# Deferring the head layer norm and its transposes across steps in a hybrid pooling and mLSTM layer

## The chip, the cores and the metric

One Trainium2 chip, all 8 of its cores. Each core runs the same program on its own share of the batch: two prompt sequences of 2048 tokens and four sample sequences of 32 tokens. The metric is device time in microseconds (us) of the slowest core. Engines are called PE (TensorE matmul), DVE (VectorE), ACT (ScalarE), POOL (GpSimd) and SP (SyncE); each takes its instructions from a queue of its own.

## The reference, cut to what matters

The layer normalises the tokens, projects them once, and splits the result into a pooling branch (4 groups of 256 channels) and an mLSTM branch (4 heads of 256). Per head and chunk of tokens the mLSTM branch computes

```
S   = einsum('bhtd,bhsd->bhts', q, k) * D
num = einsum('bhts,bhsd->bhtd', S, v) + decay0[..., None] * einsum('bhtk,bhkv->bhtv', q, C0)
h   = num / max(|nq|, exp(-m))
C   = dL * C0 + einsum('bhs,bhsk,bhsv->bhkv', wL, k, v)
...
hm  = head_layernorm(h) * g_head          # mean and variance over the 256 channels of a head
y_m = hm * sigmoid(o) * silu(zm)
```

The chunks of a sequence follow each other through C. Both branches are concatenated, projected by `w_out`, gated, added to x and normalised.

## The kernel before, in words

A core's tokens are worked in five blocks: four of 1024 prompt tokens (two per sequence) and one of 128 sample tokens. In a block, after the norm and the gates, the work is a list of steps: for i = 0 to 3, pooling group i for each half (`tg`) of 512 tokens, then head i for each half: P0 P0 H0 H0 P1 P1 H1 H1 ... H3 H3. The sample block has one half. Each step has an input projection (`pool_inproj`, 4 chunks, or `head_inproj`, 8 chunks; a chunk is 8 matmuls of 512 columns) and a dependent part (`pool_dep`, `head_dep`). `interleave` writes the queues: one piece of the dependent part of this step, then two chunks of the projection of the next step, in turn until both are empty. So a head step followed by the other half of the head has chunks behind all four of its rounds; one followed by a pooling step has chunks behind its first two rounds only; the last head step of a block has none. The first two chunks of a head projection (q) and of a pooling projection (x) are copied out of PSUM by DVE, all others by ACT. When `head_inproj` is through, POOL multiplies the two gates (`gm`), one instruction.

A round of `head_dep` (four per step, j = 0 to 3) issues in this order: the score matmuls S into bank 4 and DVE's `PT`; ACT's scaled copy `Cbf` of the state; `kv_ops(j+1)`, the 8 matmuls that project k and v of the next round, with their copies `kw` (DVE) and `vaug` (ACT); three matmuls for num (the first reads `PT`) into bank 5; two for the state; the transposes of round j-1 (`emit_tr`, from `hn`) with two DVE instructions that write `ycatT`; two DVE instructions that update `Call`; and then the layer norm of this round: six small DVE instructions on `stt`, a power on POOL, and DVE's `hn`, which reads bank 5 for the last time. The transposes of round 3 are issued when the step ends.

Banks 0 to 3 are handed out in turn by `nb()`, to chunks, `kv_ops` and transposes alike. Whoever reads a bank holds it until the read is done: the next matmul into it waits for that read. Weights of later steps are loaded by DMAs that POOL issues (`load_head_w`, `load_wout_b`), written into POOL's queue right after the second half of a head step. `pool_dep` runs its window sums as additions on POOL (`yv`), then DVE's `pooledT`, then the `wpool` matmuls.

Of the kernel before, what the change touches and what calls it, by code (L numbers as in the profile page):

```python
# [204 lines left out]
def build(mb_limit=None, dbg=False, stop=99):  # L205
# [33 lines left out]
    with st:  # L239
# [332 lines left out]
        def pool_dep(mb, g, tg, ntg):  # L572
# [9 lines left out]
            Ltot = 15 + T  # L582
            for f in range(2):
# [24 lines left out]
            for dcl in range(2):  # L608
                bk, rb = nb()
                for ccl in range(2):  # L610
                    fw.op("pe", MM(bk[:, 0:N], wpool[:, g, ccl, dcl * 128:(dcl + 1) * 128], pooledT[par][:, ccl, 0:N],
                                   start=(ccl == 0), stop=(ccl == 1)), reads=[r_wpool, r_pooled[par]], writes=[rb])
                fw.op("dve", STT(ycatT[:, 2 * g + dcl, cs], bk[:, 0:N], vecT[:, 2 * g + dcl, 1:2], szp[par][:, dcl, 0:N], ALU.mult, ALU.mult),
                      reads=[rb, r_vecT, r_szp[par]], writes=[r_yc[i] for i in range(tg * N // 128, ((tg + 1) * N + 127) // 128)])
                yield
# [51 lines left out]
        ccount = [0]  # L667

        def head_dep(mb, h, tg, ntg):
# [8 lines left out]
            pending = []  # L678
# [16 lines left out]

            kv_ops(0)
            for j in range(npt):
# [16 lines left out]
                if j + 1 < npt:  # L714
                    kv_ops(j + 1)
                fw.op("pe", MM(banks[5][0:M, 0:257], PT[cc][0:M, 0:M], vaug[cc][0:M, :], start=True, stop=False),
                      reads=[r_PT[cc], r_va[cc]], writes=[r_bk[5]])
                for dc in range(2):
                    fw.op("pe", MM(banks[5][0:M, 0:257], qT[par][:, dc, lc], Cbf[:, dc, :], start=False, stop=(dc == 1)),
                          reads=[r_qT[par], r_Cbf], writes=[r_bk[5]])  # L720
# [3 lines left out]
                while pending:  # L724
                    pending.pop(0)()
                for dc in range(2):
                    fw.op("dve", STT(Call[:, cidx, dc, :], Call[:, cidx, dc, :], dl, banks[6 + dc][:, 0:257], ALU.mult, ALU.add),
                          reads=[r_C[cidx], r_dLbc, r_bk[6 + dc]], writes=[r_C[cidx]])
                t = stt[cc]
                rt = r_stt[cc]  # L730
                fw.op("dve", lambda e, t=t, M=M: e.bn_stats(out=t[0:M, 0:6], in_=banks[5][0:M, 0:256]), reads=[r_bk[5]], writes=[rt])  # L731
                fw.op("dve", lambda e, t=t, M=M: e.bn_aggr(out=t[0:M, 6:8], in_=t[0:M, 0:6]), reads=[rt], writes=[rt])
                fw.op("dve", CP(t[0:M, 8:9], banks[5][0:M, 256:257]), reads=[r_bk[5]], writes=[rt])
                fw.op("dve", TT(t[0:M, 9:10], t[0:M, 8:9], t[0:M, 8:9], ALU.mult), reads=[rt], writes=[rt])
                fw.op("dve", TT(t[0:M, 10:11], t[0:M, 9:10], fl2, ALU.max), reads=[rt, r_tms], writes=[rt])
                fw.op("dve", STT(t[0:M, 11:12], t[0:M, 10:11], EPS, t[0:M, 7:8], ALU.mult, ALU.add), reads=[rt], writes=[rt])
                fw.op("pool", TT(t[0:M, 12:13], t[0:M, 11:12], mhalf[0:M, 0:1], ALU.pow), reads=[rt, r_mhalf], writes=[rt])
                fw.op("dve", TSC(hn[cc][0:M, :], banks[5][0:M, 0:256], t[0:M, 6:7], t[0:M, 12:13], ALU.subtract, ALU.mult),
                      reads=[r_bk[5], rt], writes=[r_hn[cc]])
                def emit_tr(cc=cc, M=M, cols=cols, lc=lc, c0=c0):  # L740
# [9 lines left out]
                pending.append(emit_tr)  # L750
# [7 lines left out]
            yield  # L758
            while pending:
                pending.pop(0)()  # L760
# [83 lines left out]
        for mi, mb in enumerate(mbs):  # L844
# [23 lines left out]
            for si_, (kind, i, tg) in enumerate(steps):  # L868
# [4 lines left out]
                if tg == ntg - 1:  # L873
# [95 lines left out]
```

How the kernel before makes its waits and increments, by code:

```python
            def run(e, handle):  # L112
                seen = {}
                def wait(o):
                    s, v = tok(o)
                    if seen.get(id(s), 0) >= v:
                        return
                    seen[id(s)] = v
                    handle.wait_ge(s, v)
                for o in self.ops[e]:
                    mx = {}
                    for d in o.deps:
                        s_, v_ = tok(d)
                        if v_ > mx.get(id(s_), (None, 0))[1]:
                            mx[id(s_)] = (s_, v_)
                    for s_, v_ in mx.values():
                        if seen.get(id(s_), 0) >= v_:
                            continue
                        seen[id(s_)] = v_
                        handle.wait_ge(s_, v_)
                    ins = o.fn(handle)
                    if o.dma_sem is not None:
                        ins.then_inc(dsem[o.dma_sem[0]], 16)
                    elif o.signal:
                        ins.then_inc(esem[e], 1)
                if e == "sp":
                    for o in final_wait_ops:
                        wait(o)
```

## Time and profile before

| what | value |
|---|---|
| median of 3 runs | 2390.25 us (2388.29 to 2394.08) |
| the profiled execution, its own time | 2394.97 us |
| span of its slowest core (first to last instruction) | 2393.4 us |
| PE busy | 1612.7 us, 67% of the span |
| DVE busy | 1030.0 us, 43% |
| ACT busy | 653.2 us, 27% |
| POOL busy | 541.8 us, 23% |
| mean granted TensorE clock | 0.859 of 2.4 GHz |

The times of the rows are us from the start of the span. A row of the timeline gives start, length, engine, line, operation, output and inputs, how many instructions are merged, and in brackets how long the engine had been idle and which work ended that. Most matmuls go through one helper line, so rows are told apart by the names of their tiles.

### The profile page before, as it was taken

Reading aid. Unit: us, or ns where it says so; the run is one execution under the profiler, and the core shown is the slowest. Engines: PE = TensorE matmul, PEld = TensorE weight load, DVE = VectorE, ACT = ScalarE, POOL = GpSimd, SP = SyncE. Lnnn points to the kernel's source line nnn. Section 1 sums busy time; section 2 is a strip of 40 time slices with the busy share of each in tenths; the row PEclk is TensorE's granted clock in tenths of the full one; section 3 lists DMA queues with packets and bytes.
Section 4 is the critical chain, followed back from the end, with each engine's and each line's share of the span. In section 5 each row is a group of like instructions: output and inputs, shape, how many; then the busy total and the mean of one; then the engine's idle time right before and its main releaser. Section 6 shows DMA issues by size and latency. Waiting matters only on the chain.

```text
span 2393.4 us, 27739 instructions; the slowest of 8 cores (2375.4 to 2393.4 us)
## 1 busy us (share of the span) xinstructions
PE 1612.7 (67%) x8304; PEld 816.5 (34%) x8304; DVE 1030.0 (43%) x2692; ACT 653.2 (27%) x1109; POOL 541.8 (23%) x642
## 2 busy tenths in 40 slices
PE   2349778668797687576976876878877748552323
PEld 2334333334443343234433433343333323431221
DVE  0024554455454554454555545635445446232113
ACT  0533223126332232163322322623213212110100
POOL 2022322311213314012132241121331410221010
PEclk9979889889798898787988988979989979576666
DMA  9274323325926136359352142591632823975784
GB/s 128 64 98 53 45 24 39 71 36 159 123 37 67 8 42 62 24 172 129 47 58 28 21 81 27 167 131 20 67 25 25 76 40 106 148 63 72 73 91 44
DMA packets 228955, 166.76 MB, mean 70 GB/s; under 512 B 17688, under 2 KB 215936, under 8 KB 228808
## 3 DMA queue, kind: packets, MB, share of 16 engines
q0 software_dynamic: 191280, 101.22, 39.6%
q1 hardware_dynamic: 37528, 63.77, 11.0%
q8 instruction: 69, 1.13, 0.2%
q14 instruction: 78, 0.64, 0.1%
HBM read 242.18 MB, written 23.99 MB: 111 GB/s over the span
## 4 chain that ended last, share of the span: by engine, by line
PE 40%; DVE 16%; DMA 13%; issue 11%; POOL 9%; ACT 8%; DVEq 1%; SPq 1%; ACTq 0%; POOLq 0%
PE ps L164 38%; DMA sb_Call<-st_C 6%; ACT sb_hT L172 5%; POOL sb_yv L176 5%; DVE sb_Call L186 4%; ACT sb_xhatn L172 3%; DMA sb_hslot<-w_ada 2%; DMA sb_xsn<-x 2%; POOL sb_stt L176 2%; PE ps L168 2%; DVE sb_stt L731 1%; DVE sb_ycatT L186 1%; DVE sb_stt L176 1%; DVE sb_PT L186 1%; DVEq L132 1%
## 5 line engine op out<-in xcount | busy, mean ns | idle before, releaser
L164 PE MATMUL ps<-sb_hT,sb_hslot 128*128 128x512 bf16 (+1 forms) x2304 | 493.8, 372 | 1.1 <-ACT sb_so L172 0.8
L164 PEld LDWEIGHTS ps<-sb_hT,sb_hslot 128*128 128x128 bf16 x2304 | 224.0, 103 | 235.8 <-issue 13.5
L176 POOL TENSOR_TENSOR sb_stt<-sb_stt,sb_mhalf 128x1 f32<-128x1 f32 (+1 forms) x144 | 79.0, 548 | 952.8 <-DVE sb_stt L186 947.3
L164 PE MATMUL ps<-sb_hslot,sb_hT 128*128 128x512 bf16 (+1 forms) x1152 | 276.3, 385 | 1.7 <-ACT sb_pstage L172 1.7
L164 PE MATMUL ps<-sb_hT,sb_pslot 128*128 128x512 bf16 (+1 forms) x1152 | 270.4, 399 | 0.0
L164 PE MATMUL ps<-sb_vaug,sb_PT 128*128 128x257 bf16 (+1 forms) x144 | 41.8, 290 | 315.3 <-DVE sb_PT L186 207.5
L186 DVE SCALAR_TENSOR_TENSOR sb_Call<-sb_Call,sb_dLbc,ps 128x257 f32<-128x257 f32 x288 | 137.9, 479 | 129.2 <-PE ps L164 111.1
L172 ACT ACT_TABLE_LOAD x83 | 106.5, 1283 | 289.3 <-PE ps L164 270.8
L164 PEld LDWEIGHTS ps<-sb_hT,sb_pslot 128*128 128x128 bf16 x1152 | 118.6, 109 | 136.0 <-issue 41.1
L186 DVE SCALAR_TENSOR_TENSOR sb_ycatT<-ps,sb_vecT,sb_gm 128x128 bf16<-128x128 bf16 (+1 forms) x288 | 97.8, 340 | 144.6 <-PE ps L168 120.4
L172 ACT ACTIVATE sb_hT<-ps,sb_modT,sb_Amod 128x128 bf16<-128x128 bf16 (+1 forms) x288 | 129.3, 449 | 75.0 <-PE ps L168 50.9
L164 PEld LDWEIGHTS ps<-sb_hslot,sb_hT 128*128 128x128 bf16 (+1 forms) x1152 | 107.6, 99 | 111.9 <-issue 11.2
L172 ACT ACTIVATE sb_vaug<-ps 128x256 bf16<-128x256 f32 (+1 forms) x144 | 55.0, 382 | 328.1 <-DVE sb_kw L181 328.1
L181 DVE TENSOR_SCALAR sb_kw<-ps,sb_wLT 128x256 bf16<-128x256 f32 (+1 forms) x144 | 69.0, 479 | 169.5 <-PE ps L164 169.2
L164 PEld LDWEIGHTS ps<-sb_vaug,sb_PT 128*128 128x128 bf16 (+1 forms) x144 | 13.9, 97 | 360.5 <-issue 356.7
L164 PE MATMUL ps<-sb_pslot,sb_ycatT 128*128 128x512 bf16 x528 | 133.7, 411 | 0.9 <-DVE sb_ycatT L186 0.9
L182 DVE TENSOR_SCALAR sb_hn<-ps,sb_stt 128x256 bf16<-128x256 f32 (+1 forms) x144 | 78.1, 543 | 116.4 <-POOL sb_stt L176 116.4
L176 POOL TENSOR_TENSOR sb_yv<-sb_xpT 128x526 f32<-128x526 f32 (+1 forms) x72 | 79.6, 1105 | 214.4 <-DVE sb_xpT L190 159.2
L168 PE MATMUL ps<-sb_identb,sb_hn 128*128 128x128 bf16 (+1 forms) x288 | 43.3, 237 | 125.3 <-DVE sb_hn L182 125.3
L172 ACT ACTIVATE sb_Cbf<-sb_Call,sb_dLbc 128x514 bf16<-128x514 f32 x144 | 103.6, 719 | 75.1 <-DVE sb_Call L186 71.4
L164 PE MATMUL ps<-sb_hslot,sb_ycatT 128*128 128x512 bf16 x528 | 119.3, 379 | 3.1 <-ACT sb_hT L172 3.1
L176 POOL TENSOR_TENSOR sb_gm<-sb_gm,sb_so 128x1024 bf16<-128x1024 bf16 (+1 forms) x36 | 70.5, 1959 | 211.4 <-ACT sb_gm L172 211.4
(117 smaller groups left out, 2061.8 us busy)
## 6 DMA issues: line engine op xcount, KB each, us to landing
sb_hslot<-w_in POOLq DMA_DIRECT2D x100, 512.0 KB, 33.5
sb_pslot<-w_in POOLq DMA_DIRECT2D x40, 512.0 KB, 11.8
sb_xsn<-x SPq DMA_DIRECT2D x33, 512.0 KB, 4.5
sb_xpT<-x SPq DMA_DIRECT2D x33, 512.0 KB
y<-sb_yo SPq DMA_DIRECT2D x33, 512.0 KB, 3.2
sb_hslot<-w_out POOLq DMA_DIRECT2D x5, 2048.0 KB
sb_pslot<-w_out POOLq DMA_DIRECT2D x20, 512.0 KB, 15.0
sb_hslot<-w_ada POOLq DMA_DIRECT2D x12, 512.0 KB, 27.4
```

The lines of the kernel that those rows point to most:

```text
L132: handle.wait_ge(s_, v_)
L164: return lambda e: e.matmul(out, lhsT=lhsT, rhs=rhs, start=start, stop=stop)
L168: return lambda e: e.transpose(out=out, in_=in_, identity=ident)
L172: return lambda e: e.activation(out=out, in_=in_, func=func, **kw)
L176: return lambda e: e.tensor_tensor(out=out, in0=in0, in1=in1, op=op)
L181: return lambda e: e.tensor_scalar(out=out, in0=in0, scalar1=s1, scalar2=None, op0=op0)
L182: return lambda e: e.tensor_scalar(out=out, in0=in0, scalar1=s1, scalar2=s2, op0=op0, op1=op1)
L186: return lambda e: e.scalar_tensor_tensor(out=out, in0=in0, scalar=scalar, in1=in1, op0=op0, op1=op1)
L731: fw.op("dve", lambda e, t=t, M=M: e.bn_stats(out=t[0:M, 0:6], in_=banks[5][0:M, 0:256]), reads=[r_bk[5]], writes=[rt])
```

## The change

Two lists outlive the steps: `pend_ln` holds the layer norms, `pend_tr` the transposes. A layer norm is issued at the start of the next round (or of the next step, before its first `kv_ops`, or at the start of the next `pool_dep`). The transposes stay where they were within a step; those of round 3 go into round 0 of the next head step, or in front of the first `wpool` matmuls of the next pooling step. The eight instructions of a layer norm are the same, but read the new bank. num goes into a bank from `nb()` in place of bank 5. The empty piece at the end of `head_dep` is gone. Behind the last step of a block both lists are emptied.

```diff
@@ pool_dep
+            flush(pend_ln)
             for f in range(2):
...
             for dcl in range(2):
+                if dcl == 0:
+                    flush(pend_tr)
                 bk, rb = nb()
...
@@ build
+        pend_ln = []
+        pend_tr = []
+
+        def flush(lst):
+            while lst:
+                lst.pop(0)()
@@ head_dep
-            pending = []
...
+            flush(pend_ln)
             kv_ops(0)
             for j in range(npt):
...
+                flush(pend_ln)
                 for dc in range(2):
...
                 if j + 1 < npt:
                     kv_ops(j + 1)
-                fw.op("pe", MM(banks[5][0:M, 0:257], PT[cc][0:M, 0:M], vaug[cc][0:M, :], start=True, stop=False),
-                      reads=[r_PT[cc], r_va[cc]], writes=[r_bk[5]])
+                bkn, rbn = nb()
+                fw.op("pe", MM(bkn[0:M, 0:257], PT[cc][0:M, 0:M], vaug[cc][0:M, :], start=True, stop=False),
+                      reads=[r_PT[cc], r_va[cc]], writes=[rbn])
...
-                while pending:
-                    pending.pop(0)()
+                flush(pend_tr)
...
-                fw.op("dve", lambda e, t=t, M=M: e.bn_stats(out=t[0:M, 0:6], in_=banks[5][0:M, 0:256]), reads=[r_bk[5]], writes=[rt])
...
-                fw.op("dve", TSC(hn[cc][0:M, :], banks[5][0:M, 0:256], t[0:M, 6:7], t[0:M, 12:13], ALU.subtract, ALU.mult),
-                      reads=[r_bk[5], rt], writes=[r_hn[cc]])
+                def emit_ln(cc=cc, M=M, fl2=fl2, bkn=bkn, rbn=rbn):
...
+                    fw.op("dve", lambda e: e.bn_stats(out=t[0:M, 0:6], in_=bkn[0:M, 0:256]), reads=[rbn], writes=[rt])
...
+                    fw.op("pool", TT(t[0:M, 12:13], t[0:M, 11:12], mhalf[0:M, 0:1], ALU.pow), reads=[rt, r_mhalf], writes=[rt])
+                    fw.op("dve", TSC(hn[cc][0:M, :], bkn[0:M, 0:256], t[0:M, 6:7], t[0:M, 12:13], ALU.subtract, ALU.mult),
+                          reads=[rbn, rt], writes=[r_hn[cc]])
...
-                pending.append(emit_tr)
+                pend_ln.append(emit_ln)
+                pend_tr.append(emit_tr)
...
-            yield
-            while pending:
-                pending.pop(0)()
@@ behind the steps of a block
+            flush(pend_ln)
+            flush(pend_tr)
```

## Rows read from the trace of the kernel before

**Rows 1.** The page: engines along the chain that ended last.
```profile
PE 40%; DVE 16%; DMA 13%; issue 11%; POOL 9%; ACT 8%; DVEq 1%; SPq 1%; ACTq 0%; POOLq 0%
```

**Rows 2.** The waits, all steps: us in total, times, longest.
```profile
PE ps L164 <- DVE sb_PT L186: 207.5, 84, 5.7
...
PE ps L168 <- DVE sb_hn L182: 125.3, 36, 5.4
```

**Rows 3.** Timeline, block 0, head 2, first half, round 0 into round 1.
```profile
388.35 0.27 PE L164 MATMUL ps<-sb_vaug,sb_PT 128*128 128x257 bf16 x1
...
388.94 3.62 PE L164 MATMUL ps<-sb_hT,sb_hslot 128*128 128x512 bf16 x16
...
390.15 0.42 DVE L731 BATCH_NORM_STATS2 sb_stt<-ps 128x6 f32<-128x256 f32 x1
...
392.73 0.54 DVE L182 TENSOR_SCALAR sb_hn<-ps,sb_stt 128x256 bf16<-128x256 f32 x1 [0.81 <-POOL sb_stt L176]
...
394.04 0.69 DVE L190 CAST sb_qT<-ps 128x512 bf16<-128x512 f32 x1 [0.17 <-DVE sb_qT L190]
...
395.25 0.27 PE L164 MATMUL ps<-sb_vaug,sb_PT 128*128 128x257 bf16 x1 [0.86 <-DVE sb_PT L186]
```

**Rows 4.** Timeline, the same step, round 1 into rounds 2 and 3.
```profile
399.47 0.27 PE L164 MATMUL ps<-sb_qT,sb_kT 128*128 128x128 bf16 x2
...
400.56 0.54 DVE L182 TENSOR_SCALAR sb_hn<-ps,sb_stt 128x256 bf16<-128x256 f32 x1 [0.80 <-POOL sb_stt L176]
...
401.50 0.27 PE L164 MATMUL ps<-sb_vaug,sb_PT 128*128 128x257 bf16 x1
...
407.78 0.27 PE L164 MATMUL ps<-sb_vaug,sb_PT 128*128 128x257 bf16 x1 [1.87 <-DVE sb_PT L186]
```

**Rows 5.** Timeline, round 3 and the border to the second half.
```profile
408.46 3.62 PE L164 MATMUL ps<-sb_hT,sb_hslot 128*128 128x512 bf16 x16
...
412.99 0.55 DVE L182 TENSOR_SCALAR sb_hn<-ps,sb_stt 128x256 bf16<-128x256 f32 x1 [0.80 <-POOL sb_stt L176]
413.20 2.12 POOL L176 TENSOR_TENSOR sb_gm<-sb_gm,sb_so 128x1024 bf16<-128x1024 bf16 x1 [0.32 <-ACT sb_gm L172]
413.68 0.27 PE L168 MATMUL ps<-sb_identb,sb_hn 128*128 128x128 bf16 x2 [1.61 <-DVE sb_hn L182]
413.79 1.89 PE L164 MATMUL ps<-sb_hslot,sb_hT 128*128 128x512 bf16 x8
...
417.36 0.27 PE L164 MATMUL ps<-sb_vaug,sb_PT 128*128 128x257 bf16 x1
```

**Rows 6.** Timeline, second half, num of round 1.
```profile
424.75 0.27 PE L164 MATMUL ps<-sb_vaug,sb_PT 128*128 128x257 bf16 x1 [1.35 <-DVE sb_PT L186]
```

**Rows 7.** Timeline, borders from heads 1 and 2 to the pooling step.
```profile
352.16 0.55 POOL L176 TENSOR_TENSOR sb_stt<-sb_stt,sb_mhalf 128x1 f32<-128x1 f32 x1 [6.33 <-DVE sb_stt L186]
...
352.87 4.46 POOL L198 DMA_DIRECT2D sb_hslot<-w_in  x5 [0.16 <-issue]
353.51 0.37 PE L168 MATMUL ps<-sb_identb,sb_hn 128*128 128x128 bf16 x2 [5.06 <-DVE sb_hn L182]
...
357.31 1.11 POOL L176 TENSOR_TENSOR sb_yv<-sb_xpT 128x526 f32<-128x526 f32 x1
...
366.73 1.86 PE L164 MATMUL ps<-sb_pooledT,sb_wpool 128*128 128x512 bf16 x4 [3.74 <-DVE sb_pooledT L176]
...
443.49 1.23 POOL L198 DMA_DIRECT2D sb_hslot<-w_out  x1 [0.37 <-POOL sb_stt L176]
```

**Rows 8.** Stretches: length, busy PE, PEld, DVE, ACT, POOL, granted clock, DMA share, GB/s.
```profile
405.40:407.80 2.40, 0.53 (x5) 0.25 (x3) 1.12 (x4) 1.84 (x4) 0.55 (x1) 1.00 0.00 0
407.80:411.20 3.40, 3.40 (x20) 1.85 (x21) 2.10 (x6) 0.77 (x1) 0.00 (x0) 1.00 0.00 0
...
452.00:456.60 4.60, 0.57 (x3) 0.08 (x1) 2.10 (x5) 0.60 (x1) 3.37 (x3) 1.00 1.05 144
456.70:460.10 3.40, 2.98 (x8) 1.12 (x9) 1.68 (x3) 0.00 (x0) 2.70 (x3) 0.57 1.16 168
```

More of the change, by code:

```diff
@@ L715, in head_dep @@
                     kv_ops(j + 1)
-                fw.op("pe", MM(banks[5][0:M, 0:257], PT[cc][0:M, 0:M], vaug[cc][0:M, :], start=True, stop=False),
-                      reads=[r_PT[cc], r_va[cc]], writes=[r_bk[5]])
+                bkn, rbn = nb()
+                fw.op("pe", MM(bkn[0:M, 0:257], PT[cc][0:M, 0:M], vaug[cc][0:M, :], start=True, stop=False),
+                      reads=[r_PT[cc], r_va[cc]], writes=[rbn])
                 for dc in range(2):
-                    fw.op("pe", MM(banks[5][0:M, 0:257], qT[par][:, dc, lc], Cbf[:, dc, :], start=False, stop=(dc == 1)),
-                          reads=[r_qT[par], r_Cbf], writes=[r_bk[5]])
+                    fw.op("pe", MM(bkn[0:M, 0:257], qT[par][:, dc, lc], Cbf[:, dc, :], start=False, stop=(dc == 1)),
+                          reads=[r_qT[par], r_Cbf], writes=[rbn])
                 for dc in range(2):
@@ L728, in head_dep @@
                           reads=[r_C[cidx], r_dLbc, r_bk[6 + dc]], writes=[r_C[cidx]])
-                t = stt[cc]
-                rt = r_stt[cc]
-                fw.op("dve", lambda e, t=t, M=M: e.bn_stats(out=t[0:M, 0:6], in_=banks[5][0:M, 0:256]), reads=[r_bk[5]], writes=[rt])
-                fw.op("dve", lambda e, t=t, M=M: e.bn_aggr(out=t[0:M, 6:8], in_=t[0:M, 0:6]), reads=[rt], writes=[rt])
-                fw.op("dve", CP(t[0:M, 8:9], banks[5][0:M, 256:257]), reads=[r_bk[5]], writes=[rt])
@@ L734, in head_dep @@
[L734 to L737, printed above, removed]
-                fw.op("dve", TSC(hn[cc][0:M, :], banks[5][0:M, 0:256], t[0:M, 6:7], t[0:M, 12:13], ALU.subtract, ALU.mult),
-                      reads=[r_bk[5], rt], writes=[r_hn[cc]])
@@ L740, in emit_tr @@
-                def emit_tr(cc=cc, M=M, cols=cols, lc=lc, c0=c0):
+                def emit_ln(cc=cc, M=M, fl2=fl2, bkn=bkn, rbn=rbn):
+                    t = stt[cc]
+                    rt = r_stt[cc]
+                    fw.op("dve", lambda e: e.bn_stats(out=t[0:M, 0:6], in_=bkn[0:M, 0:256]), reads=[rbn], writes=[rt])
+                    fw.op("dve", lambda e: e.bn_aggr(out=t[0:M, 6:8], in_=t[0:M, 0:6]), reads=[rt], writes=[rt])
+                    fw.op("dve", CP(t[0:M, 8:9], bkn[0:M, 256:257]), reads=[rbn], writes=[rt])
+                    fw.op("dve", TT(t[0:M, 9:10], t[0:M, 8:9], t[0:M, 8:9], ALU.mult), reads=[rt], writes=[rt])
+                    fw.op("dve", TT(t[0:M, 10:11], t[0:M, 9:10], fl2, ALU.max), reads=[rt, r_tms], writes=[rt])
+                    fw.op("dve", STT(t[0:M, 11:12], t[0:M, 10:11], EPS, t[0:M, 7:8], ALU.mult, ALU.add), reads=[rt], writes=[rt])
+                    fw.op("pool", TT(t[0:M, 12:13], t[0:M, 11:12], mhalf[0:M, 0:1], ALU.pow), reads=[rt, r_mhalf], writes=[rt])
+                    fw.op("dve", TSC(hn[cc][0:M, :], bkn[0:M, 0:256], t[0:M, 6:7], t[0:M, 12:13], ALU.subtract, ALU.mult),
+                          reads=[rbn, rt], writes=[r_hn[cc]])
@@ L741, in emit_tr @@
+                def emit_tr(cc=cc, M=M, cols=cols, lc=lc, c0=c0, h=h, par=par):
                     bk, rb = nb()
```

## The prediction

> **What bounds the kernel now.** I read the chain that ended last first: PE carries 40% of it, DVE 16%, POOL 9% [rows 1]. So PE sets the time only where nothing makes it wait, and the second view, the waits, says where it does. Two of PE's waits belong to the change: the first num matmul waits 207.5 us for `PT`, and the transposes wait 125.3 us, 36 times, for `hn` [rows 2]. The second is what the change aims at. The third view is the timeline of one head, to see what sets the pace of a round.
>
> Rounds 1 to 2 of a first half are in balance: num follows num by 6.25 us without idle [rows 3, 4]. Round 2 to 3 has no `kv_ops` behind it and still takes 6.28 us, with 1.87 us of idle PE [rows 4]: that is DVE's own chain (state update, layer norm, `PT`). So what hides the layer norm today is 16 chunk matmuls (3.62 us [rows 3]) and the 8 of `kv_ops`. DVE works in order, and `PT` of the next round stands behind the layer norm in both kernels: bank 5 never is what num waits for, and a second bank for num frees nothing.
>
> **What the change does, part by part.** No instruction is added or removed; order and banks change.
>
> *The bank.* A full round now asks `nb()` five times (k and v, num, transposes, two chunks) for four banks. `kv_ops(j+2)` is the fourth request behind num of round j, so it takes num's bank and must wait until `hn` of round j has read it. This holds for `kv_ops(3)` in every step with chunks, for `kv_ops(2)` where round 0 carries transposes of the step before (second halves), and for `kv_ops(0)` behind a first half, which waits for `hn` of round 3.
>
> *B, `kv_ops(3)`.* `hn` of round 1 ends at 400.56 + 0.54 = 401.10; a matmul follows `hn` by 0.14 us (413.68 behind 412.99 + 0.55) [rows 4, 5]. From the first `kv_ops` matmul to num are 1.7 us (two such groups and a score pair take 417.36 - 413.79 = 3.57 [rows 5]). num comes at 402.94 in place of 401.50: 1.44 us. It happens in 16 first halves and the 12 second halves of heads 0 to 2: 28 x 1.44 = 40 us. For the sample block's three such rounds I take the same: 4 us.
>
> *C, border from first to second half.* The projection generator writes `gm` into POOL's queue before the next step flushes the layer norm; so the power of round 3 now stands behind `gm`. `gm` runs 413.20 to 415.32 [rows 5]; the power (0.55 [rows 7]) ends at about 415.9, `hn` (0.55) at 416.55, `kv_ops(0)` starts at 416.7 and num at 416.7 + 3.57 = 420.3, against 417.36 [rows 5]. Loss 2.9 us, 16 times: 46 us. Before, the transposes waited there 1.61 us [rows 5]; this is inside the difference.
>
> *A, round 0 of a first half.* The layer norm is issued behind DVE's two copies of the next q. The second chunk ends at 388.94 + 3.62 = 392.56, its copy (0.69) at 393.3 [rows 3]. The layer norm lasts 3.12 us from its first instruction to the end of `hn` (390.15 to 393.27 [rows 3]), so `hn` starts at 395.9, and num follows the start of `hn` by 0.94 to 1.06 us [rows 4]: 396.9 in place of 395.25. Loss 1.6 us, 16 times: 26 us.
>
> *D, round 0 of a second half.* The same delay behind the two copies of x, and `kv_ops(2)` waits for the bank too. Counted from num (417.36): the second chunk ends after 4.3, its copy after 5.0, `hn` after 8.1, num of round 1 after 8.1 + 0.14 + 1.7 = 9.9; before it was 424.75 - 417.36 = 7.4 [rows 5, 6]. Loss 2.5 us, 12 times: 30 us. The four last head steps have no chunks and no such copies: nothing.
>
> *G, border to a pooling step.* Here the change gives. PE no longer stands 5.06 us before the transposes [rows 7]. But what the chain needs next is `pooledT`, behind POOL's additions: PE waits for it 3.74 us more at 366.73 [rows 7]. The additions stand behind the power in both kernels. What moves is the DMA issue: load_head_w and `load_wout_b` are now written ahead of the power, into time in which POOL waits anyway. The additions start behind the power, at 352.8 in place of 357.31 [rows 7]: 4.5 us, at heads 0 and 1; behind head 2 only the 1.23 us issue and 0.37 us of idle stand there, about 1.5 us [rows 7]. 8 x 4.5 + 4 x 1.5 = 42 us. The bounds are nothing and the full wait, 12 x 5.06 = 61; I take 42, since POOL's queue is what the rows show binding. The transposes at the end of a block and of the sample block's steps stay where they are or lie behind state loads: nothing. The moved transposes (two matmuls and two DVE writes of `ycatT`) pass chunks that PE has ready, and the first of DVE's work that waits for PE again; SP's queue, which carries the state's DMAs, keeps its order, as `Call` is updated where it was.
>
> *A rule to weigh.* By the rows, num waits for `PT` and not for its bank [rows 2, 4]. The Trainium skill's Perfetto Trace Analysis, section Matmuls, says that independent matmul groups should rotate through different PSUM banks, so that the copy out of one overlaps the matmuls of the next. By that rule the new bank for num would be a gain, and the sum would be that of the rival below. The row speaks against it here: what was free of the layer norm until now, k and v, becomes its successor in the bank.
>
> *The clock.* PE's new idle stretches are about 4.6 us at C (the last chunk ends at 408.46 + 3.62 = 412.1, `kv_ops(0)` starts at 416.7 [rows 5]), 3.8 us at D, 2.3 us at A and 1.5 us at B. Behind an idle 1.87 us the granted clock stays at 2.4 GHz (1.00); behind an idle 4.6 us it is 0.57 over 3.4 us, so mostly 1.2 GHz [rows 8], which costs dense work some 1.5 us. No row shows it for D's place; its cost is between nothing and 1.5 us. I take 1.6 us for each C (26), 1.1 for each D (13), 0.25 for each A (4), none for B, and 2 us per block (8) since PE will stand longer before `pooledT`: 51 us, an estimate from rows 8. The bounds: nothing, and 3.0 us (two such stretches) at all 28 C and D, 1.5 at all A, 8 at the pooling borders: 116.
>
> **Sum.** 40 + 4 + 46 + 26 + 30 - 42 = +104 us without the clock, +155 us with it. Against the profiled execution (2394.97, 1.6 us outside its 2393.4 us span) that is 2550; the median of the runs is 4.7 us lower, so 2390.25 + 155 = 2545 us, 6.5% slower.
>
> **The rivals.** (1) *The clock holds.* All waits as above, but idle stretches under 5 us cost nothing more: 2390 + 104 = 2494. For it: the clock after 1.87 us of idle; against it: the clock after 4.6 us [rows 8]. (2) *The clock falls at each stretch, and for longer:* 2390 + 104 + 116 = 2610. (3) *Faster: the banks come free in time.* One mechanism: `hn` of round j is done before PE reaches `kv_ops(j+2)`. Then B and its sample share vanish, C turns into the 1.61 us saved, and D keeps only the late copies (as A, 1.1 us by 12 = 13): -42 - 26 + 26 + 13 = -29, so 2361. It decides where `hn` ends by 399.6, when the score pair is issued (399.47); the row says 401.10 [rows 4], 1.5 us too late, and the change moves no work off DVE ahead of it. (4) *No change.* No one mechanism lands there: with G at its bound of 61, C halved, B gone and the clock at full speed it is still 2390 + 104 - 19 - 23 - 40 = 2412. It is what lies between rivals 1 and 3.
>
> **Chances and range.** The forecast, 2510 to 2580: 0.5. Rival 1 with its surroundings, 2470 to 2510: 0.2. Rival 2, 2580 and above: 0.18. Rival 3: 0.08. No change: 0.04. The range 2480 to 2620 leaves out rivals 3 and 4 and the edges of 1 and 2, some 2 in 10. A measurement of this kernel tells about 0.3% (7 us) from no change: faster 0.08, same 0.04, slower 0.88.
>
> **What the profile after will show.** The matmuls of `kv_ops` (`ps<-sb_hslot,sb_hT`) get a wait for `hn` or for its releaser, some 1.5 to 4.7 us, four times per first half and second half together; num's wait for `PT` shrinks to the rounds without `kv_ops`, plus A. `gm` runs before the power at each border between halves. The transposes' wait falls from 36 times to the four block ends and little more. POOL's additions follow the power by 0.1 us at borders to pooling. The forecast is wrong if `kv_ops` starts right behind the score pair, if the additions do not start earlier, or if the granted clock of head steps stays near 1.00 (then 2494).

## The result: 7.4% slower, 6.5% forecast

| | before | after |
|---|---|---|
| median of 10 runs each, us | 2394.04 | 2574.8 |
| ratio of after to before, 95% interval | | 1.074 (1.0705 to 1.0774) |
| profiled execution, us | 2394.97 | 2575.57 |
| span of its slowest core, us | 2393.4 | 2574.0 |
| mean granted clock, by core | 0.857 to 0.863 | 0.844 to 0.849 |

The forecast was 2545 us, 6.5% slower, with 2480 to 2620 as its range. In some executions of most kernels here, groups of cores are granted less clock and the time is some per cent longer; the ratios leave those out, and where too few others were left no ratio is given.

The profile page of after: busy time by engine, the chain that ended last, and from the groups of instructions the matmuls of `kv_ops` (busy time, mean ns | idle time ahead of them and what ended most of it).

```profile
PE 1681.0 (65%) x8304; PEld 837.3 (33%) x8304; DVE 1030.3 (40%) x2692; ACT 652.9 (25%) x1109; POOL 539.6 (21%) x642
...
PE 40%; DVE 17%; DMA 12%; issue 10%; POOL 9%; ACT 9%; SPq 1%; DVEq 1%; ACTq 0%; POOLq 0%
...
L164 PE MATMUL ps<-sb_hslot,sb_hT 128*128 128x512 bf16 (+1 forms) x1152 | 329.5, 440 | 168.0 <-DVE sb_hn L182 168.0
```

The counts are those of before; DVE, ACT and POOL are as busy as they were. The chain has hardly other shares [rows 1], so it does not point at the cause. The last line does: the `kv_ops` matmuls, which the change does not edit, now stand idle 168.0 us, all of it behind `hn`. The waits of after (us in total, times, longest) put it beside the others:

```profile
PE ps L164 <- DVE sb_PT L186: 201.8, 64, 5.7
...
PE ps L164 <- DVE sb_hn L182: 183.8, 71, 4.5
...
PE ps L168 <- DVE sb_hn L182: 25.2, 5, 5.3
```

Against [rows 2], the transposes' wait for `hn` fell from 36 times to 5 and gave back 100 us of idle PE. In its place stands a wait of matmuls for `hn`, 71 times and 183.8 us, that was not among the listed waits before. That is the change in two lines: a wait moved, from an operation with nothing urgent behind it to one with the next round behind it.

The timeline of the step shown before: block 0, head 2, first half, from num of round 0 to num of the second half's round 1 (start, duration, then in brackets the idle time and what ended it).

```profile
407.08 0.27 PE L164 MATMUL ps<-sb_vaug,sb_PT 128*128 128x257 bf16 x1
...
415.52 0.27 PE L164 MATMUL ps<-sb_vaug,sb_PT 128*128 128x257 bf16 x1 [2.39 <-DVE sb_PT L186]
...
420.73 0.54 DVE L182 TENSOR_SCALAR sb_hn<-ps,sb_stt 128x256 bf16<-128x256 f32 x1 [0.80 <-POOL sb_stt L176]
...
421.42 1.89 PE L164 MATMUL ps<-sb_hslot,sb_hT 128*128 128x512 bf16 x8 [1.50 <-DVE sb_hn L182]
...
423.14 0.27 PE L164 MATMUL ps<-sb_vaug,sb_PT 128*128 128x257 bf16 x1
...
429.29 0.27 PE L164 MATMUL ps<-sb_vaug,sb_PT 128*128 128x257 bf16 x1 [1.76 <-DVE sb_PT L186]
...
434.72 2.11 POOL L176 TENSOR_TENSOR sb_gm<-sb_gm,sb_so 128x1024 bf16<-128x1024 bf16 x1 [6.48 <-ACT sb_gm L172]
436.79 0.55 POOL L176 TENSOR_TENSOR sb_stt<-sb_stt,sb_mhalf 128x1 f32<-128x1 f32 x1
437.45 0.54 DVE L182 TENSOR_SCALAR sb_hn<-ps,sb_stt 128x256 bf16<-128x256 f32 x1 [3.73 <-POOL sb_stt L176]
438.14 3.37 PE L164 MATMUL ps<-sb_hslot,sb_hT 128*128 128x512 bf16 x8 [4.55 <-DVE sb_hn L182]
...
443.38 0.27 PE L164 MATMUL ps<-sb_vaug,sb_PT 128*128 128x257 bf16 x1
...
450.94 0.55 DVE L182 TENSOR_SCALAR sb_hn<-ps,sb_stt 128x256 bf16<-128x256 f32 x1 [0.80 <-POOL sb_stt L176]
451.63 3.21 PE L164 MATMUL ps<-sb_hslot,sb_hT 128*128 128x512 bf16 x8 [3.86 <-DVE sb_hn L182]
...
454.64 0.42 PE L164 MATMUL ps<-sb_vaug,sb_PT 128*128 128x257 bf16 x1
```

Read it from num to num, against [rows 3 to 6]: 8.44 us where it was 6.90 (step A); 7.62 where it was 6.25 (B); 6.15 where it was 6.28; 14.09 over the border where it was 9.58 (C); 11.26 where it was 7.39 (D). At C the order on POOL is plain to see: `gm`, then the power, then `hn`, then `kv_ops(0)`, each starting as the one before it ends. The first group of `kv_ops` behind that wait takes 3.37 us in place of 1.89, which the windows of the same core explain (length, busy us of PE, PEld, DVE, ACT and POOL with counts, granted clock, DMA):

```profile
435.00:438.10 3.10, 0.00 (x0) 0.00 (x0) 0.54 (x1) 0.00 (x0) 2.34 (x2) 1.00 0.00 0
438.10:441.50 3.40, 3.36 (x10) 1.35 (x11) 0.00 (x0) 0.00 (x0) 0.00 (x0) 0.54 0.00 0
441.50:444.90 3.40, 3.40 (x22) 1.84 (x20) 1.70 (x5) 1.38 (x3) 0.00 (x0) 0.96 0.00 0
```

Behind 4.55 us of idle the granted clock is 0.54 for 3.4 us (mostly 1.2 GHz), then 0.96 (2.4 GHz): 10 matmuls run in one stretch, 22 in the next.

The border from head 1 to its pooling step, where the change gives:

```profile
369.36 4.46 POOL L198 DMA_DIRECT2D sb_hslot<-w_in  x5 [0.16 <-issue]
...
375.58 0.56 POOL L176 TENSOR_TENSOR sb_stt<-sb_stt,sb_mhalf 128x1 f32<-128x1 f32 x1 [1.76 <-DVE sb_stt L186]
376.11 1.05 POOL L176 TENSOR_TENSOR sb_yv<-sb_xpT 128x526 f32<-128x526 f32 x1
...
385.46 1.86 PE L164 MATMUL ps<-sb_pooledT,sb_wpool 128*128 128x512 bf16 x4 [2.43 <-DVE sb_pooledT L176]
```

The loads are issued while POOL waits for the layer norm, and the additions start 0.53 us behind the start of the power, where it was 5.15 [rows 7].

Over all instances of a step, the mean distance from num to num against the forecast (core 1 of before, core 3 of after):

| step | times | before to after, us each | total, us | forecast, us |
|---|---|---|---|---|
| A, round 0, first half | 16 | 6.96 to 8.45 | +24 | 26 + 4 clock |
| B, round 1, first half | 16 | 6.19 to 7.77 | +25 | 23 |
| B, round 1, second half | 12 | 6.24 to 7.84 | +19 | 17 |
| C, border to second half | 16 | 9.62 to 14.23 | +74 | 46 + 26 clock |
| D, round 0, second half | 12 | 7.51 to 11.37 | +46 | 30 + 13 clock |
| G, borders to pooling | 12 | 37.29, 40.87, 42.39 to 34.28, 36.87, 40.76 (heads 0, 1, 2) | -34 | -42 + 8 clock |
| last head's second half | 4 | | +4 | 0 |
| sample block, its `kv_ops(3)` | 3 | 6.00 to 9.31 | +10 | 4 |
| sample block, from a step's last num to the next step's first | 3 | 61.4 to 66.9 | +16 | 0 |

They add up to 184 us; the spans differ by 181, and small terms of both signs are left out. Counted by blocks on the same two cores, from the first num of the first block to the first num of the sample block, the four prompt blocks take 2040.6 us in place of 1886.3: +154, where the forecast had 151. The sample block, from its first num to its last, takes 288.9 in place of 261.5: +27, where the forecast had 4. Of the 154 us, 59 are PE busy for longer with the same number of matmuls (1477.4 us against 1418.6), the price of the clock, and 95 are idle PE; the forecast had 51 and 100.

### The profile page after: what moved, and what is told of

It is laid out like the page before. It is cut to its first block, busy times and chain, and to the rows that moved or that the text cites. A ratio compares the mean times of both kernels' runs of the same rounds, so it can differ in the third digit from the quotient of the medians.

```text
span 2574.0 us, 27752 instructions; the slowest of 8 cores (2562.5 to 2574.0 us)
## 1 busy us (share of the span) xinstructions
PE 1681.0 (65%) x8304; PEld 837.3 (33%) x8304; DVE 1030.3 (40%) x2692; ACT 652.9 (25%) x1109; POOL 539.6 (21%) x642
## 4 chain that ended last, share of the span: by engine, by line
PE 40%; DVE 17%; DMA 12%; issue 10%; POOL 9%; ACT 9%; SPq 1%; DVEq 1%; ACTq 0%; POOLq 0%
PE ps L164 38%; DMA sb_Call<-st_C 6%; ACT sb_hT L172 4%; POOL sb_yv L176 4%; DVE sb_Call L186 4%; POOL sb_stt L176 3%; ACT sb_xhatn L172 3%; DMA sb_hslot<-w_ada 2%; DMA sb_xsn<-x 2%; DVE sb_stt L744 2%; PE ps L168 2%; DVE sb_stt L176 2%; DVE sb_ycatT L186 2%; DVE sb_hn L182 1%; POOL sb_gm L176 1%
## 5 line engine op out<-in xcount | busy, mean ns | idle before, releaser
L164 PE MATMUL ps<-sb_hT,sb_hslot 128*128 128x512 bf16 (+1 forms) x2304 | 509.9, 380 | 10.5 <-DVE sb_hn L182 9.0
L164 PE MATMUL ps<-sb_hslot,sb_hT 128*128 128x512 bf16 (+1 forms) x1152 | 329.5, 440 | 168.0 <-DVE sb_hn L182 168.0
L164 PE MATMUL ps<-sb_hT,sb_pslot 128*128 128x512 bf16 (+1 forms) x1152 | 262.0, 388 | 6.9 <-DVE sb_hn L182 6.9
L164 PE MATMUL ps<-sb_vaug,sb_PT 128*128 128x257 bf16 (+1 forms) x144 | 43.4, 301 | 338.9 <-DVE sb_PT L186 201.8
L164 PEld LDWEIGHTS ps<-sb_hslot,sb_hT 128*128 128x128 bf16 (+1 forms) x1152 | 117.8, 109 | 322.8 <-issue 245.7
L176 POOL TENSOR_TENSOR sb_yv<-sb_yv 128x524 f32<-128x524 f32 (+5 forms) x108 | 110.3, 1021 | 19.7 <-POOL sb_yv L176 3.4
```

The costliest lines, as they stand in the source:

```text
L164: return lambda e: e.matmul(out, lhsT=lhsT, rhs=rhs, start=start, stop=stop)
L176: return lambda e: e.tensor_tensor(out=out, in0=in0, in1=in1, op=op)
```

## The experiments

**Five banks.** The first question is whether the wait for `hn` is the bank's doing. Bank 5, which num used before, joins the ring; nothing else changes.

```diff
-            i = big_i[0] % 4
+            i = (0, 1, 2, 3, 5)[big_i[0] % 5]
```

> The changed kernel, with the idle bank 5 added to the four that are handed out in turn; nothing else is altered. Theory (k and v projections wait because they inherit num's bank): rounds 1 to 2 go back from 7.8 us to 6.2, round 0 of a second half from 11.4 to about 8.6, the border between halves from 14.2 to about 10.6 (there the second k and v projection now inherits the bank), so about 2415 us, between 2400 and 2435. Rival (the late layer norm itself costs the time, not the bank): nothing but the order of instructions matters, the time stays above 2550.

Measured: ratio 1.0267 (1.0243 to 1.029), profiled 2468.92 us. The rival (over 2550) falls: one bank more gives back 4.7 of the 7.4 per cent. But the rest is larger than I expected. In the second half B is gone (round 1 to 2 takes 6.28 us on core 0, 6.49 as a mean over the cores), while on core 0 C is still 1.69 us above before, D 1.66 and A 1.62. At the border the wait is not away but one group later:

```profile
415.10 2.12 POOL L176 TENSOR_TENSOR sb_gm<-sb_gm,sb_so 128x1024 bf16<-128x1024 bf16 x1 [6.59 <-ACT sb_gm L172]
...
417.83 0.54 DVE L182 TENSOR_SCALAR sb_hn<-ps,sb_stt 128x256 bf16<-128x256 f32 x1 [3.74 <-POOL sb_stt L176]
...
418.52 1.89 PE L164 MATMUL ps<-sb_hslot,sb_hT 128*128 128x512 bf16 x8 [2.72 <-DVE sb_hn L182]
```

`kv_ops(0)` had run at 413.80; now `kv_ops(1)` is the one that takes num's bank. And in the first half round 1 to 2 is still 0.88 us above before on average: in 10 of its 16 instances on core 0 the granted clock is 0.78 to 0.80 over the round, which then takes 7.4 to 7.7 us, and in the other six 1.00 and 6.17 us, each time behind the same 2.5 us of idle PE in step A. I had left that out. The sample block's steps lose as in the changed kernel (below).

**`gm` behind the power.** This undoes only POOL's order at C; the four banks stay.

```diff
+            flush(pend_ln)
             fw.op("pool", TT(gm[par][:, :, 0:N], gm[par][:, :, 0:N], so[par][:, :, 0:N], ALU.mult), ...)
```

> The changed kernel, with the pending layer norm issued ahead of the gate product at the end of a head projection, so that the power stands ahead of it in POOL's queue. Theory: the border between halves returns from 14.2 us to about 9.5 us, its share of the clock too, 16 times: 75 us less, about 2500 us (2490 to 2515). Rival (the border is long because k and v wait for a bank whatever POOL does, or the clock stays low): less than 30 us, above 2545.

Measured: 2507.78 us, ratio 1.0419 (1.0398 to 1.0439). C went from 14.23 to 9.50 us, 16 x 4.73 = 76 us, which is also what it had cost; A, B and D stayed.

```profile
422.50 0.54 DVE L182 TENSOR_SCALAR sb_hn<-ps,sb_stt 128x256 bf16<-128x256 f32 x1 [0.80 <-POOL sb_stt L176]
422.71 2.12 POOL L176 TENSOR_TENSOR sb_gm<-sb_gm,sb_so 128x1024 bf16<-128x1024 bf16 x1 [0.32 <-ACT sb_gm L172]
423.19 1.89 PE L164 MATMUL ps<-sb_hslot,sb_hT 128*128 128x512 bf16 x8 [1.62 <-DVE sb_hn L182]
```

`kv_ops(0)` still inherits num's bank and still waits for `hn`, but 1.62 us, as long as the transposes in its place before [rows 5], and the group runs in 1.89 us. So C needs two things together: the inherited bank, and `gm` ahead of the power.

**Layer norm in its round.** Layer norms of rounds 0 to 2 are emitted at once, as before; that of round 3 stays deferred.

```diff
-                pend_ln.append(emit_ln)
+                if j + 1 < npt:
+                    emit_ln()
+                else:
+                    pend_ln.append(emit_ln)
```

> The changed kernel, with the layer norms of rounds 0 to 2 issued in their own round again; only that of round 3 crosses the step. Theory: round 0 of a first half returns from 8.45 to 6.95 us (16 times), round 0 of a second half from 11.4 to about 8.1 (12 times; the bank still makes k and v wait); rounds 1 to 2 stay at 7.8, the border at 14.2. 24 + 39 = 63 us less, about 2511 us (2500 to 2525). Rival (the place in the queue is indifferent, only the bank counts): within 10 us of the changed kernel.

Measured: 2520.24 us, ratio 1.0471 (1.0445 to 1.0497). A is gone (6.83 us) and D falls to 8.27; B stays at 7.7 and C at 14.6. A layer norm emitted early does not free num's bank early enough for `kv_ops(3)`: B is the bank alone, A is the late layer norm alone, and D needs both: with five banks, or with the layer norm in its round, most of it goes. The 0.76 us that are left of D here are as much as the transposes-only run below shows there with num in bank 5 (0.79), so they are the deferred transposes' and not the bank's.

**Loads behind the power again.** This takes from the change what I held to be its only gain; PE stays free of the transposes' wait.

```diff
                 if tg == ntg - 1:
+                    if kind == "H":
+                        flush(pend_ln)
                     if kind == "P":
```

> The changed kernel, with the layer norm of the last round of a head issued ahead of the weight loads that POOL starts behind the second half, as before the change; the transposes still cross the step. Theory (the gain at the border to a pooling step comes from the loads that no longer stand between the power and the additions): the gain of 34 us goes, about 2609 us (2600 to 2615). Rival (the gain comes from PE no longer waiting in front of the transposes): the gain stays, about 2575 us.

Measured: 2606.24 us, ratio 1.0827 (1.0802 to 1.0852). The borders behind heads 0, 1 and 2 take 40.09, 41.75 and 42.43 us on core 0 (39.38, 41.42 and 42.40 as means over the cores): no better than before, at head 0 2 to 3 us worse. Head 1's border on core 1:

```profile
388.58 10.36 PE L164 MATMUL ps<-sb_hT,sb_pslot 128*128 128x512 bf16 x32
392.51 0.55 POOL L176 TENSOR_TENSOR sb_stt<-sb_stt,sb_mhalf 128x1 f32<-128x1 f32 x1 [6.38 <-DVE sb_stt L186]
393.22 4.47 POOL L198 DMA_DIRECT2D sb_hslot<-w_in  x5 [0.16 <-issue]
397.65 1.12 POOL L176 TENSOR_TENSOR sb_yv<-sb_xpT 128x526 f32<-128x526 f32 x1
```

PE has its 32 matmuls without a wait, and the additions start 5.14 us behind the power's start, as in [rows 7]. The overlap that the change is about, PE no longer held by the transposes, is worth nothing or less at the pooling borders; the order of POOL's queue is worth all of it.

**Transposes only.** Num back in bank 5 and every layer norm at once: of the change, only the deferred transposes are left.

```diff
-                bkn, rbn = nb()
+                bkn, rbn = banks[5], r_bk[5]
...
-                pend_ln.append(emit_ln)
+                emit_ln()
```

> One part of the change alone: the transposes of round 3 cross the step; the layer norm is issued in its own round and num stays in bank 5, as before. Theory: the border between halves loses the 1.6 us wait (16 times, 26 us); at the border to a pooling step POOL's loads and additions bind, so hiding PE's 5.06 us wait gives nothing there; the four last head steps lose 0.8 us each. About 2394 - 23 = 2371 us (2362 to 2380). Rival (the transposes' wait of PE is the gain, at every border): 26 + 12 x 5.06 = 87 us less, about 2310 us.

Measured: median 2415.48 us, before on that chip 2387.73, no ratio. The six cores granted 0.855 to 0.859 took 2366.7 to 2374.4 us, cores 4 and 5, granted 0.814 and 0.813, 2413.2 and 2416.3. On core 0 C gives 1.70 us each (7.92 us against 9.62), 27 us, which is the transposes' 1.61 us of [rows 5]. D takes back 0.79 each, 9.5 us: the deferred transposes' two `ycatT` writes now stand ahead of the state update. I had not foreseen that. Other steps of core 0 lose too: the border behind head 0 takes 39.61 us against 37.29, and round 1 to 2 of a second half 6.79 against 6.25. So there is no gain even without the lower clock: the kernel before, on this chip, had cores granted 0.855 or more at 2357.7 to 2374.3 us, and this one's were at 2361.3 to 2374.4. The expected 23 us are not there.

**Transposes and loads.** Additionally the last layer norm of a second half stays pending, so that the loads are issued ahead of its power.

```diff
-                emit_ln()
+                if j + 1 < npt or tg + 1 < ntg:
+                    emit_ln()
+                else:
+                    pend_ln.append(emit_ln)
```

> The kernel of the run with the transposes alone, and the layer norm of the last round of a head's second half behind POOL's weight loads, as in the change; num in bank 5. Theory: the gain at the border to pooling comes back in full, 34 us or a little more, without the costs: about 2337 us (2325 to 2348). Rival (the gain needs num in a bank of its own): about 2371 us.

Measured: median 2419.48 us, no ratio. In its profile all cores are at 0.801 to 0.833, with spans of 2375.6 to 2414.4 us. In another execution two cores at 0.864 and 0.866 took 2332.3 and 2334.8 us, about the 2337 expected, but the two slowest of that execution, at 0.798 and 0.8, 2416.6. As a kernel's time the 2337 were not to be had. They had also been counted from 2394, while the cores of the kernel before that were granted 0.864 or more on this chip took 2357.7 to 2364.6 us: the two cores gained about 26 us, not the 57 expected.

**Norm behind the additions.** In the prompt blocks the last layer norm goes behind the first pooling step's work, its transposes to the start of the second step (the sample block as in the run above).

```diff
-            flush(pend_ln)
+            if ntg == 1:
+                flush(pend_ln)
+            elif tg > 0:
+                flush(pend_tr)
...
-                if dcl == 0:
+                if dcl == 0 and ntg == 1:
                     flush(pend_tr)
...
+            flush(pend_ln)
```

> As the run before, but in the four prompt blocks the layer norm of the last round stands behind the whole first pooling step, and its transposes at the start of the second. Theory: if POOL's additions are what binds at that border, they can start behind the loads and need not wait for the power: 2.4 us earlier behind heads 0 and 1, about 5 behind head 2, 12 borders, some 30 us less than the run before, about 2307 us (2295 to 2325). Rival (PE's chunks bind there once the loads are out of the way): within 8 us of the run before.

Measured: median 2462.22 us, no ratio, inconclusive by the kernel's time. In one execution cores 4 and 5, at 0.863 and 0.866, took 2316.3 and 2314.6 us, cores 6 and 7, at 0.786 and 0.785, 2455.7 and 2455.1. That fast pair has no trace. In the profiled execution cores 0 and 1, granted 0.859 and 0.860, took 2354.6 and 2356.6 us, and the borders on core 0 took 37.25, 39.64 and 40.39 us: at heads 0 and 1 some 3 us longer than on core 3 of the kernel without this step (33.88, 36.99 and 40.75, in the repeat below), and 0.4 shorter at head 2. So the traced cores do not show the expected 2.4 and 5 us, and why another pair was so fast stays open.

**Loads only.** The kernel before, with one thing of the change: the weight loads that POOL issues are written ahead of the last layer norm of a second half. Num, banks and transposes stay as they were (`emit_ln` wraps the eight layer norm instructions).

```diff
+                if j + 1 < npt or tg + 1 < ntg:
+                    emit_ln()
+                else:
+                    late.append(emit_ln)
...
-            while pending:
-                pending.pop(0)()
+            if tg + 1 < ntg:
+                while pending:
+                    pending.pop(0)()
+            else:
+                late.extend(pending)
...
                             load_wout_b()
+                while late:
+                    late.pop(0)()
```

> The kernel before, with one thing changed: POOL's weight loads behind the second half of a head are issued ahead of the last layer norm, and so are no longer between the power and the additions. Transposes and num stay as before, so PE still waits its 5 us in front of the transposes. Theory (POOL's queue is what binds at the border to a pooling step): the additions start 4.5 us earlier behind heads 0 and 1; PE, with its wait kept, then becomes the bound: 1.4 us gained behind head 0, 3.6 behind head 1, 1.5 behind head 2, 26 us in all, a ratio of about 0.989. Rival (the gain needs PE freed of the transposes' wait): no change, within 5 us.

Measured: ratio 0.9927 (0.9887 to 0.9968), median 2376.34 us against 2404.89: 0.7% faster than before, all eight cores of the profiled execution at 0.858 to 0.861. The rival (no change) falls.

```profile
340.95 4.47 POOL L198 DMA_DIRECT2D sb_hslot<-w_in  x5 [0.16 <-issue]
...
347.12 0.56 POOL L176 TENSOR_TENSOR sb_stt<-sb_stt,sb_mhalf 128x1 f32<-128x1 f32 x1 [1.70 <-DVE sb_stt L186]
347.65 1.05 POOL L176 TENSOR_TENSOR sb_yv<-sb_xpT 128x526 f32<-128x526 f32 x1
...
348.47 0.37 PE L168 MATMUL ps<-sb_identb,sb_hn 128*128 128x128 bf16 x2 [5.08 <-DVE sb_hn L182]
...
357.01 1.02 PE L164 MATMUL ps<-sb_pooledT,sb_wpool 128*128 128x512 bf16 x4
```

PE still waits 5.08 us for the transposes, but the pooling matmuls wait for nothing, where they waited 3.74 us before [rows 7]. The borders give 1.87, 5.19 and 0.45 us at heads 0, 1 and 2: 4 x 7.51 = 30 us, of which the time shows some 18 (0.7% of 2404.89): there is a loss elsewhere, and the sample block will show it.

**Transposes and loads, once more.** The earlier kernel of that name, unchanged, beside loads only on one chip.

> The two harmless parts of the change together (transposes across the step, layer norm of the last round behind the loads, num in bank 5), timed again beside the run with the loads alone. Theory: 17 us at the borders between halves beyond the run with the loads alone, and 10 us less lost at the borders to pooling: a ratio of about 0.98 where the granted clock stays as before. Rival (a fuller PE is granted less clock, and the gain is given back): a lower granted clock on some cores, and a ratio above 1.

Measured: ratio 1.0206 (1.0106 to 1.0307), which by its interval is slower than before, but not clearly by 2%. It rests on two executions, in which every core was granted 0.798 to 0.830; all eight took 2401 to 2460 us. The spans and clocks of two cores in the profiled execution:

```profile
core 3: 2346.8 us, clock 0.865
...
core 7: 2413.7 us, clock 0.810
```

On core 3 the steps did what they should: C 7.71 us (16 x 1.90 = 30 us gained), the pooling borders 36 us, D costs 9.5. Its span is 47 us under that of before's core 1, but only 14 to 37 under those of the cores of before that were granted 0.855 or more on this chip (2360.8 to 2383.5 us, median 2372.8). The kernel is slower all the same, because the slowest core counts. The windows of cores 3, 5 and 7 over the same 40 us of head steps:

```profile
360.00:400.00 40.00, 37.24 (x192) 17.81 (x190) 19.27 (x57) 15.82 (x24) 5.69 (x7) 1.00 0.00 1
...
360.00:400.00 40.00, 37.25 (x193) 17.91 (x192) 19.64 (x58) 16.39 (x24) 5.67 (x7) 1.00 0.00 1
...
360.00:400.00 40.00, 39.30 (x167) 17.39 (x164) 16.79 (x47) 13.45 (x21) 5.87 (x6) 0.81 0.00 1
```

Core 7 is busier on PE (39.30 us) and finishes fewer matmuls (167 against 192), at a granted clock of 0.81. In this stretch it is not idle PE that lowers the clock.

**Loads only in the prompt blocks.** The table above has one term with no place in my sum: the sample block's steps, where no num runs for some 55 to 65 us. I took its 16 us for noise until I set that distance (mean over the three steps and the eight cores) beside where the loads stand:

| kernel | loads | us |
|---|---|---|
| before | behind the power | 57.5 |
| loads behind the power again | behind | 57.3 |
| transposes only | behind | 54.0 |
| after | ahead | 64.4 |
| five banks | ahead | 66.4 |
| `gm` behind the power | ahead | 66.0 |
| layer norm in its round | ahead | 65.3 |
| transposes and loads (and once more) | ahead | 61.7 (64.1) |
| norm behind the additions | ahead | 62.2 |
| loads only | ahead | 64.2 |

So the loads-only kernel was run with the move in the prompt blocks alone, and the kernel with the move everywhere again beside it.

```diff
-                if j + 1 < npt or tg + 1 < ntg:
+                if j + 1 < npt or tg + 1 < ntg or not mb["prompt"]:
...
-            if tg + 1 < ntg:
+            if tg + 1 < ntg or not mb["prompt"]:
```

> The loads-only kernel, with the loads moved in the four prompt blocks alone; in the sample block they are issued behind the last layer norm, as in before. The question is the sample block's wait between two head steps (num of the last round to num of the next step's first): 57.5 us in before as a mean over its cores, 64.2 in loads only, 64.4 in after, 57.3 where the change's loads went behind the power again. Theory: it is not noise; the earlier weight loads run on the same DMA engines as the state's write-out and read-in, and delay them. Then this kernel has 57 to 58 us there, the prompt borders keep their gain (about 35.5, 35.7 and 41.9 us), and the time is 3 x 6.7 = 20 us below loads only: ratio to before about 0.984 (0.981 to 0.988). Rival, noise between chips: the wait is anywhere from 54 to 67, and the ratio as in loads only, 0.993.

> The loads-only kernel once more, beside its version for the prompt blocks alone, on one chip. Theory (collision): 64 to 65 us in the sample block's waits and a ratio to before of about 0.993, some 20 us above the other version. Rival (noise): the same time as the other version within 7 us.

Measured: 2351.99 us against 2390.22, ratio 0.9842 (0.9808 to 0.9875), where 0.984 was expected; the distance is 56.8 us, and the prompt borders keep their gain (35.4, 35.7, 41.9 as means over the cores). The other kernel got no ratio (its profiled execution took 2372.7 us) and has 63.1 us there again. With these two, every kernel with the loads ahead has 61.7 us or more and every one with them behind 57.5 or less, on each chip where both kinds ran, so noise between chips is not the explanation. Of loads only in the prompt blocks, then of loads only again, the transfers behind the first sample head on core 4:

```profile
2085.82 0.37 SPq L198 DMA_DIRECT2D C_o<-sb_Call  x1
...
2087.37 0.38 SPq L198 DMA_DIRECT2D sb_Call<-st_C  x1
2088.16 4.42 POOL L198 DMA_DIRECT2D sb_hslot<-w_in  x5
...
2106.90 0.93 SPq L198 DMA_DIRECT2D sb_Call<-st_C  x1
...
2137.20 3.09 SPq L198 DMA_DIRECT2D pool_o<-sb_pstage  x4
```

```profile
2085.10 4.42 POOL L198 DMA_DIRECT2D sb_hslot<-w_in  x5
...
2089.32 0.37 SPq L198 DMA_DIRECT2D C_o<-sb_Call  x1
...
2093.09 5.70 SPq L198 DMA_DIRECT2D sb_Call<-st_C  x1
...
2125.54 0.60 SPq L198 DMA_DIRECT2D sb_Call<-st_C  x1
...
2148.70 3.10 SPq L198 DMA_DIRECT2D pool_o<-sb_pstage  x4
...
2150.59 0.64 ACT L172 ACTIVATE sb_pstage<-ps 15x256 f32<-15x256 f32 x2 [49.07 <-DMA pool_o<-sb_pstage]
...
2151.63 0.37 PE L164 MATMUL ps<-sb_vaug,sb_PT 32*32 32x257 bf16 x1 [45.33 <-ACT sb_vaug L172]
```

In the one, the last state's write-out (`C_o`) and the first read-in (`st_C`) are issued before the five weight loads of 512 KB; in the other behind them, and from the first read-in to the second it is 32.5 us in place of 19.5. The transfers meet, and those that the next head needs come second. How this reaches PE goes by two more queues: PE stands 45.33 us before the next head's first num for ACT's `vaug`, ACT stands 49.07 us before it at the copy into `pstage`, until the pooling step's write-out (`pool_o`) has read that buffer, and `pool_o` stands in SP's queue behind the four read-ins. In the kernel with the loads behind, the read-ins are through sooner, and `pool_o` is issued 54.7 us behind the last num (2082.53) in place of 62.7 (2086.04). What PE waits for there is thus a pooling write-out queued behind the state, and not the state itself; no run moved `pool_o` ahead of the read-ins.

**The sample block's loads late.** The same correction in the changed kernel: its pending layer norm is flushed ahead of the loads, in the sample block alone.

```diff
                 if tg == ntg - 1:
+                    if kind == "H" and not mb["prompt"]:
+                        flush(pend_ln)
                     if kind == "P":
```

> The changed kernel, with the pending layer norm flushed ahead of the weight loads in the sample block alone. Theory (the loads collide with the state's transfers): the wait between the sample block's head steps falls from 64.4 to about 57.5 us, and the time by 3 x 6.9 = 21 us against after: about 2554 (2545 to 2562), ratio 1.064 to 1.067. Rival (noise): no change against after, about 2575, ratio 1.074.

Measured: median 2582.82 us, no ratio; the profiled execution took 2510.42 us. Its sample steps have 47.0 us, 17 less than after and 10 less than expected, so the direction is that of the theory and the size is not: this wait varies with more than the loads. The sample block of "loads behind the power again" is written exactly like this one and had 57.3 us on another chip, so the same code can differ by 10 us between two runs: that the loads' place matters is shown by all the kernels together, its size only to within some us. I count this run as inconclusive.

## Why the prediction was right, and where not

*The bank* held. `kv_ops` waits for `hn` where the count of five requests on four banks said; 27 (B, where 28 were forecast), 16 (C), 12 (D) and 3 (sample) are 58 of the 71 waits. Ten of the others are chunks of a pooling projection, 0.5 to 0.8 us each, and three are chunks of a head projection in the sample block, 3.0 us each. Five banks gave 107 us back. *B* was forecast at 1.44 us each and measured 1.59: 44.6 us against 40. *A* was 24 against 26, and the run with the layer norm in its round took it away alone.

*C* was right as a chain of times, not only as a sum. Forecast: `kv_ops(0)` 8.92 us behind num of round 3 (416.7 - 407.78); measured 438.14 - 429.29 = 8.85. What followed took 5.24 us in place of 3.57, nearly all of it in the slower group of `kv_ops` (3.37 against 1.89): 1.67 against 1.6 forecast for the clock. *D*: `hn` was to end 8.1 us behind num and ended 8.11 behind it (450.94 + 0.55 - 443.38). From there to num, 3.15 us where 1.84 were worked out without the clock: 1.31 against 1.1.

*G* was right in its size (-34 against -42 + 8) and in its reason: it comes from POOL's queue, not from PE. Two runs show that from both sides: without the loads' move the gain is gone, with it alone it is there with no work deferred into the next step. The split by head was less good: 3.0, 4.0 and 1.6 us at heads 0, 1 and 2, where 4.5, 4.5 and 1.5 less 0.7 each for the clock were forecast. But I counted it in the prompt blocks only, and took it for nothing in the sample block, where it is a loss.

*The clock* was the choice between the forecast and rivals 1 and 2. The rows of C and D bear out their 39 of the forecast's 51 us (1.67 and 1.31 each); no row separates the other 12 (A and the pooling borders), and the 59 us by which PE is busy longer in the prompt blocks say that 51 was the right size. Rival 1 (the clock holds, 2494) falls with the 0.54 behind C, rival 2 (2610) with the 0.96 one stretch later. Rival 3 (faster, 2361) falls with the 1.50 us that `kv_ops(3)` waits for `hn`. The Trainium skill's rule on rotating matmul groups through banks (Perfetto Trace Analysis, section Matmuls) does not agree with this case: the rotation took num's bank off a private place and put it in the way of k and v.

What was off is 26 us, 181 measured against 155, and 23 of it lie in the sample block (27 against 4); that the prompt blocks come out at 154 against 151 is in part small errors that cancel (A 6 too high, B 4 and D 3 too low):

- *The sample block's steps, "nothing"*: +16, or 3 x 6.9 = 21 by the means over the cores. This is the step that failed in kind. I wrote that the transposes there lie behind state loads, and did not ask what the earlier weight loads do to those: they go ahead of the state's transfers, and delay the read-ins and with them the write-out that ACT and then PE wait for.
- *The sample block's `kv_ops(3)`, 4*: 10. I took the wait of the prompt blocks, 1.44 us. Here `kv_ops(3)` waits 2.81, 3.64 and 3.64 us for `hn`, as the chunks in front of it have 128 columns and cover less, and its group can take 3.57 us in place of 1.89 behind that.
- *The four last head steps, "nothing"*: +4. I looked at chunks and copies only. The `ycatT` pair of the deferred transposes goes ahead of the state update in every round 0; the last head has no chunks to hide it. The transposes-only run, with num in bank 5, lengthens these steps by the same 1.0 us (18.78 to 19.79, means over the cores), and shows the pair at D, 0.79 us each.
- *"num's wait for `PT` shrinks"* (no term of the sum): in count, 84 to 64, but hardly in total, 207.5 to 201.8 us: the waits at A grew, 0.86 [rows 3] to 2.39 us.

## What to carry to other kernels

Before a result is moved into a ring of shared banks, count the requests per round against the banks and name the next user of the one it takes: work that was free of a late reader becomes its successor. When work is deferred, read every in-order queue that it is moved past; here the loss at the borders and the only gain at the pooling steps were both the place of a 0.55 us power in POOL's queue. Ask of each transfer that starts earlier which other transfer it now runs ahead of: moving the weight loads gave 0.9927 where it was done everywhere, 0.9842 where it was left out beside the state's transfers, and either beat the whole change. And price an idle stretch of PE with the slower matmuls behind it, here 1.3 to 1.7 us behind 3.9 to 4.6 us of idle.

## What the runs showed of the hardware

I had not expected the granted clock of 0.81 over tens of microseconds of dense head steps in the kernels with a fuller PE. It takes back more than they gain: within one execution of one kernel, 2346.8 us on a core at a mean of 0.865 and 2413.7 on one at 0.810. The Trainium skill (TensorE: Matmul & The Clock Gate, section Seeing it yourself) describes a limiter that sets a whole die to 13/16 of the clock when three of its cores run dense matmuls. The level agrees (13/16 is 0.8125). That it takes a whole die does not agree with the rows: over the same 40 us cores 6 and 7 were at 0.81 and cores 4 and 5, of the same die, at 0.97 and 1.00; as means of the execution, cores 2 and 3 had 0.858 and 0.865 and cores 0 and 1, of their die, 0.822. Why some pairs of cores are held and others not, and whether a fuller PE is what sets it off, is not settled: the profiles of the kernels with the denser PE showed it and those of the loads-only kernels did not. Over all executions on one chip, 50 of 64 cores of transposes and loads had a mean under 0.835, against 28 of 104 of before and 11 of 72 of loads only; but on another chip 24 of 48 of loads only had it too, some executions of before have cores at a mean of 0.82 (2407.8 us) and below, and no run varied the density alone.
